# Attention with three score pairs, one accumulator bank, q by heads and keys placed by DMA

**Profiler page.** The page is one execution under the profiler, slowest core; times in us unless marked ns, Lnnn a source line. Parts: engine busy times, 40 slices in busy tenths (PEclk is TensorE's granted clock), DMA queues, the critical chain, the costliest instruction groups (busy, mean ns, idle before and its releaser), DMA issues.

```text
span 656.6 us, 16404 instructions; the slowest of 8 cores (653.2 to 656.6 us)
## 1 busy us (share of the span) xinstructions
PE 538.5 (82%) x5433; PEld 328.0 (50%) x5527; DVE 460.1 (70%) x1261; ACT 447.7 (68%) x643; POOL 339.8 (52%) x414
## 2 busy tenths in 40 slices
PE   0337699868788999999778888999999999999991
PEld 0334445634344555555455555555555555555540
DVE  2746663427877647778788864777778878888767
ACT  1212464634656645666687989999999899998944
POOL 5000460043425531311316569678779898998847
PEclk9999699979989999999998999999999999999996
DMA  8996657094006950000570033022151122211014
GB/s 190 187 143 193 190 74 112 2 60 38 1 2 118 76 69 2 1 1 1 106 197 2 1 92 88 19 66 65 35 146 50 65 66 98 66 57 41 3 34 160
DMA packets 39282, 47.90 MB, mean 73 GB/s; under 512 B 9856, under 2 KB 31360, under 8 KB 39008
## 3 DMA queue, kind: packets, MB, share of 16 engines
q0 software_dynamic: 15872, 14.14, 18.0%
q1 hardware_dynamic: 23328, 32.71, 16.8%
HBM read 50.37 MB, written 8.39 MB: 90 GB/s over the span
## 4 chain that ended last, share of the span: by engine, by line
PE 26%; ACT 9%; DVE 8%; issue 6%; POOL 2%; DVEq 0%; ACTq 0%; POOLq 0%
PE pair L1554 12%; ACT PT L1625 9%; PE pair L1572 5%; PE pair L1580 5%; PE pair L1539 2%; DVE xh L1730 1%; DVE Kn L1669 1%; DVE Kn L1670 1%; PE pair L1519 1%; DVE Ot L1710 1%; DVE VA L1674 1%; POOL wout L1442 1%; DVE st6o L1776 1%; PE pair L1515 0%; PE pair L1568 0%
## 5 line engine op out<-in xcount | busy, mean ns | idle before, releaser
L1625 ACT ACTIVATE PT<-pair 128x1024 bf16<-128x1024 f32 x288 | 281.0, 1021 | 27.8 <-PE pair L1554 23.5
L1572 PEld LDWEIGHTS pair<-VA,PT 128*128 128x128 bf16 x2304 | 108.3, 97 | 65.8 <-issue 2.0
L1554 PE MATMUL pair<-Q,Kn 128*128 128x512 bf16 x414 | 125.2, 380 | 12.1 <-ACT PT L1625 9.5
L1572 PE MATMUL pair<-VA,PT 128*128 128x65 bf16 x2304 | 116.8, 193 | 1.3 <-ACT PT L1625 0.6
L782 POOL TENSOR_TENSOR Vw<-Vtm,wt 128x516 bf16<-128x516 bf16 x36 | 38.0, 1060 | 69.9 <-PE pair L933 65.7
L1580 PE MATMUL pair<-wout,ycatT 128*128 128x512 bf16 x217 | 70.6, 379 | 2.8 <-DVE uT L1747 0.7
L1554 PEld LDWEIGHTS pair<-Q,Kn 128*128 128x128 bf16 x432 | 34.4, 97 | 36.5 <-issue 18.3
L1011 ACT ACTIVATE Cs<-Cst,Et 128x129 bf16<-128x129 f32 x128 | 40.8, 394 | 10.9 <-DVE Cst L1121 10.9
L1554 PE MATMUL pair<-Q,Kh 128*128 128x512 bf16 x140 | 41.7, 378 | 4.3 <-ACT PT L1625 3.2
L311 PE MATMUL pair<-uT,rope 128*128 128x512 bf16 (+1 forms) x156 | 35.5, 392 | 11.8 <-DVE uT L520 11.3
L1121 DVE SCALAR_TENSOR_TENSOR Cst<-Cst,Et,pair 128x129 f32<-128x129 f32 x136 | 38.0, 342 | 7.2 <-PE pair L923 7.2
(11 more groups left out here) (286 smaller groups left out, 1186.9 us busy)
## 6 DMA issues: line engine op xcount, KB each, us to landing
ycatT<-w_ada POOLq DMA_DIRECT2D x4, 1024.0 KB, 27.9
extra<-x SPq DMA_DIRECT2D x6, 512.0 KB, 8.0
Kh<-x SPq DMA_DIRECT2D x6, 512.0 KB, 10.3
uT<-x SPq DMA_DIRECT2D x12, 256.0 KB, 3.9
out<-uT SPq DMA_DIRECT2D x12, 256.0 KB, 2.5
xcT<-x SPq DMA_DIRECT2D x10, 256.0 KB, 3.4
out<-xcT SPq DMA_DIRECT2D x10, 256.0 KB, 2.4
qnT<-x SPq DMA_DIRECT2D x4, 512.0 KB, 4.0
```

The lines of the kernel that those rows point to most:

```text
L1554: m = eng.matmul(SC[g % 2][:, 512 * k:512 * k + 512], lhsT=KA[hp][a][:, kt * 128:kt * 128 + 128], rhs=Qp[P % 2][a][:], start=True, stop=True)
L1572: m = eng.matmul(ACC[a][:, t, 0:65], lhsT=PT[g % 3][:, k, 128 * t:128 * t + 128], rhs=VA[:, kt, 2 * hp + a, 0:65], start=False, stop=(kt = ...
L1625: eng.activation(out=PT[n % 3][:].rearrange("p k t -> p (k t)"), in_=SC[n % 2][:], func=AF.Exp, scale=ATT_SCALE).then_inc(a_exp, 1)
```

**Old kernel.**

| what | value |
|---|---|
| device time, median of 3 runs | 658.02 us (657.88 to 658.69) |
| span of the profiled execution, slowest core | 656.6 us (cores 653.2 to 656.6) |
| busy: TensorE, VectorE, ScalarE, GpSimd | 538.5, 460.1, 447.7, 339.8 us |
| 288 exponentials (L1625) | 281.0 us busy, 27.8 us idle before them, 23.5 of that until scores (L1554) |
| score products, keys of heads 2 to 7 (L1554) | 12.1 us idle before them, 9.5 of that until an exponential |
| exponentials between 400 us and the last (ends 628.6 us) | 219, 213.6 us busy, 16.0 us idle before them |
| exponentials between 320 and 400 us | 73 |
| VectorE tasks between 320 and 390 us | keys (L1669, L1670) 19.0 us, values (L1674) 11.3 us |
| one cast or product of q, 64 x 512 from PSUM | 0.68 to 0.69 us |
| output products (L1580) | 70.6 us busy |

**Reference program.**

```python
q = (rms_norm(q_a, g_qa) @ w_qb).reshape(b, t, H_A, DN_A + DR_A)
kv = (rms_norm(kv_a, g_kva) @ w_kvb).reshape(b, t, H_A, DN_A + DV_A)
...
s = jnp.einsum('bqhd,bkhd->bhqk', qn_i, kn) + jnp.einsum('bqhr,bkr->bhqk', qr_i, kr)
p = jax.nn.softmax(s.astype(jnp.float32) * scale, axis=-1).astype(v.dtype)
return jnp.einsum('bhqk,bkhd->bqhd', p, v)
...
hb = jax.nn.sigmoid(o_m) * h_cell.transpose(0, 2, 1, 3).reshape(b, t, W_B).astype(o_m.dtype)
hb = layer_norm(hb.reshape(b, t, H_B, DH_B)).reshape(b, t, W_B) * mh_g + skip * xc
y_a = att * jax.nn.silu(z_a)
y_b = hb * jax.nn.silu(z_m)
return jnp.concatenate([y_a, y_b], axis=-1) @ w_out
...
h_new = layer_norm(ALPHA * h + gate * y) * ln_g + ln_b
```

**Patch.** It has six parts, all in the attention section but for the first q:

- From step 72 (period 4) on, three score pairs and five buffers for exponentials, with the product three steps behind its score; before that two pairs and four buffers. The fifth buffer is the space of the key and value weights.
- One accumulator bank for all heads, started by its first product and no longer by a product of zeros; the first product of each head stands one step later. The end of a head is a reciprocal and two operations instead of a reciprocal and four.
- q is made by heads, 128 rows at once (64 plain, 32 rotary, 32 swapped), multiplied by one table whose first 64 rows are ones; one buffer for each head.
- Keys of a later period are taken from PSUM in one operation of 128 rows; two DMAs then put the halves in their places.
- The gated part of mix is one VectorE operation instead of two of GpSimd, and the skip part one GpSimd operation instead of four.
- From period 4 on all side tasks and both halves of the output projection use bank 7; before it three side banks are used in turn. Each engine has a list of its own, its tasks placed by fractions of a step. The two transposes share one task.

```diff
+                elif kind == "aq":
                     e.wait_ge(t_pj, g + 1)
...
-                    for i in range(4):
+                    e.wait_ge(p_one, 1)
+                    for i in range(2):
                         e.wait_ge(d_rope2[i], 16)
-                    for a in range(2):
-                        r = slice(64 * a, 64 * a + 64)
-                        m = eng.tensor_tensor(out=Q0[a][64:128, :], in0=bk[r, :], in1=rope2[r, 0:512], op=ALU.mult)
-                    m.then_inc(v_pj, 1)
+                    eng.tensor_tensor(out=Qh[f][:], in0=bk, in1=rope2[:, 0:512], op=ALU.mult).then_inc(v_pj, 1)
...
-    Qp = [Q0, [sbx(sa, "Q1%d" % a, [128, 512], BF16) for a in range(2)]]
...
-    PT = [sbx(sa, "PT%d" % i, [128, 2, 512], BF16) for i in range(3)]
+    PT = [sbx(sa, "PT%d" % i, [128, 2, 512], BF16)[:] for i in range(4)] + [wkv[:].rearrange("p i h n -> p i (h n)")]
...
+    On = tri_f[:].rearrange("p a (t n) -> p (a t) n", n=64)
...
-    SC = [pair[0], pair[1]]
-    ACC = [bank_of[4 + a][:, 0:264].rearrange("p (t n) -> p t n", n=66) for a in range(2)]
...
+    NS, DEEP = 288, 72
+    SC = [pair[0], pair[1], pair[2]]
+    ACC = bank_of[6][:, 0:264].rearrange("p (t n) -> p t n", n=66)
     OUT = bank_of[7]
...
+    def pair_no(g):
+        return g % 2 if g < DEEP else (g - DEEP) % 3
+
+    def slot_no(g):
+        return g % 4 if g < DEEP else (g - DEEP) % 5
+
+    def product_at(j):
+
+        lag = 2 if j < DEEP else 3
+        return j + lag + (1 if j % 9 == 0 else 0)
...
+    turn = [4, 5, 7]
+
+    def add(at, evac_at, *k):
+        n = len(aux)
+        aux.append(k)
+        if at < DEEP:
+            aux_bank.append(turn[sum(1 for b in aux_bank) % 3])
+        else:
+            aux_bank.append(7)
+        two = k[0] in ("q", "both")
+        put(pe, at, "aux", n, 0 if two else -1)
+        if two:
+            put(pe, at + (1 if at < DEEP else 0), "aux", n, 1)
+        put(ve, evac_at, "evac", n)
+
...
+    for g in range(NS):
+        put(pe, g, "score", g)
+        put(pe, product_at(g) + 0.1, "pv", g)
+        if g % 9 == 8:
+            h = g // 9
+            put(ve, product_at(g) + (0.9 if h % 2 == 0 else 0.95), "end", h)
+    K0 = ((0, 0.9), (1, 1.9), (2.2, 3.3), (2.3, 4.1), (6, 6.9))
+    KF = ((2.3, 2.9), (4, 4.9), (5, 5.9), (6, 6.9), (7, 7.9))
...
+        if P:
+            todo.append((4, 5.9, "q", P, 1) if shallow else (7, 7.9, "q", P, 1) if last else (5, 5.9, "q", P, 1))
+            todo.append((7, 8.9, "both", P - 1) if shallow else (5, 5.9, "both", P - 1) if last else (7, 8.0, "both", P - 1))
+        if not last:
+            todo.append((10, 11.95, "q", P + 1, 0) if shallow else (10, 10.9, "q", P + 1, 0))
+        else:
+            todo.append((10, 11.0, "mix", 15))
...
+            j = P - 4
+            for at, ks in ((12.3, (4, 5, 6)), (14.3, (7, 0)), (15.3, (1, 2)), (16.3, (3,))):
+                for k in ks:
+                    put(pe, p0 + at, "op", j, 0, k)
+            put(ve, p0 + 16.9, "oadd", j, 0)
+            for at, ks in (((18.3, (4, 5)), (19.3, (6, 7)), (20.3, (0,)), (21.3, (1, 2, 3))) if not last else
+                           ((17.3, (4, 5)), (18.3, (6, 7, 0)), (19.3, (1, 2, 3)))):
+                for k in ks:
+                    put(pe, p0 + at, "op", j, 1, k)
...
             for i in range(3):
-                for a in range(2):
-                    for lo in (64, 96):
-                        eng.dma_start(out=KA[i + 1][a][lo:lo + 32, :], in_=Kh[0][64:96, :]).then_inc(d_kn[i], 16)
+                for lo in (64, 96):
+                    eng.dma_start(out=KA[i + 1][1][lo:lo + 32, :], in_=Kh[0][64:96, :]).then_inc(d_kn[i], 16)
...
+            for i in range(3):
+                ka, kb = KA[i + 1]
+                e.wait_ge(v_aux, ano["k", i + 1, 4] + 1)
+                eng.dma_start(out=kb[0:64, :], in_=ka[64:128, :]).then_inc(d_ka[i], 16)
+                e.wait_ge(d_kn[i], 32)
+                e.wait_ge(d_ka[i], 16)
+                eng.dma_start(out=ka[64:128, :], in_=kb[64:128, :]).then_inc(d_kb[i], 16)
             e.wait_ge(t_aux, ano["v", 3, 4] + 1)
...
-            def mix1(c):
-                b, cc = c // 4 + 1, c % 4
-                cs = slice(c * 128, c * 128 + 128)
-                e.wait_ge(v_xh, c)
-                eng.tensor_scalar(out=xw, in0=OM[b][:, cc, :].rearrange("p (h n) -> p h n", n=128), scalar1=1.0, scalar2=1.0,
-                                  op0=ALU.mult, op1=ALU.add).then_inc(p_mx, 1)
-                e.wait_ge(p_mx, 3 * c + 1)
-                eng.tensor_tensor(out=xw, in0=xw, in1=ycatT[:, 4:8, cs], op=ALU.mult).then_inc(p_mx, 1)
+            e.wait_ge(p_set2, 2)
+            skip = vecs[:, V_SKIP:V_SKIP + 4].unsqueeze(2).to_broadcast([128, 4, 128])
...
-                e.wait_ge(v_aux, ano["mix", c - 1] + 1 if c else 0)
-                for h in range(4):
-                    m = eng.tensor_scalar(out=xs[:, h, :], in0=xcT[:, h, 256 + c * 128:384 + c * 128],
-                                          scalar1=vecs[:, V_SKIP + h:V_SKIP + h + 1], scalar2=1.0, op0=ALU.mult,
-                                          op1=ALU.mult)
-                m.then_inc(p_mx, 1)
+                if c:
+                    e.wait_ge(v_aux, both_no(c - 1, "mix") + 1)
+                eng.tensor_tensor(out=xs, in0=xcT[:, :, 256 + c * 128:384 + c * 128], in1=skip, op=ALU.mult).then_inc(p_ms, 1)
...
                 hp = P % 4
                 e.wait_ge(d_kr, 48)
                 if 1 <= P < 4:
-                    e.wait_ge(d_kn[P - 1], 64)
+                    e.wait_ge(d_ka[P - 1] if a else d_kb[P - 1], 16)
+                    e.wait_ge(d_kn[P - 1], 32)
                     e.wait_ge(v_aux, ano["k", P, 4] + 1)
                 if P:
-                    e.wait_ge(v_aux, ano["qr", P] + 1)
-                e.wait_ge(a_exp, g - 1)
+                    e.wait_ge(v_aux, ano["q", P, a] + 1)
+                if g >= DEEP:
+                    e.wait_ge(v_aux, side_banks + 1)
+                e.wait_ge(a_exp, one_before(scored, pair_no(g), g) + 1)
                 for k in range(2):
                     kt = 2 * s + k
-                    m = eng.matmul(SC[g % 2][:, 512 * k:512 * k + 512], lhsT=KA[hp][a][:, kt * 128:kt * 128 + 128],
-                                   rhs=Qp[P % 2][a][:], start=True, stop=True)
+                    m = eng.matmul(SC[pair_no(g)][:, 512 * k:512 * k + 512], lhsT=KA[hp][a][:, kt * 128:kt * 128 + 128],
+                                   rhs=Qh[a][:], start=True, stop=True)
                 m.then_inc(t_sc, 1)
...
             def product(g):
                 P, a, s = g // 18, (g % 18) // 9, g % 9
                 hp = P % 4
+                e.wait_ge(p_set2, 2)
                 if P < 4:
-                    e.wait_ge(v_aux, ano["v", P, 4] + 1)
-                    e.wait_ge(p_set2, 3)
+                    e.wait_ge(v_aux, ano["v", P, s // 2] + 1)
                 e.wait_ge(a_exp, g + 1)
-                if s == 0 and P:
-                    e.wait_ge(v_end, 2 * (2 * P + a) - 2)
-                if s == 0:
-                    eng.matmul(bank_of[4 + a][:, 0:264], lhsT=zero, rhs=finite, start=True, stop=False)
+                if s == 0 and g:
+                    e.wait_ge(v_end, 3 * (2 * P + a) - 1)
                 for k in range(2):
                     kt = 2 * s + k
                     for t in range(4):
-                        m = eng.matmul(ACC[a][:, t, 0:65], lhsT=PT[g % 3][:, k, 128 * t:128 * t + 128], rhs=VA[:, kt, 2 * hp + a, 0:65],
-                                       start=False, stop=(kt == NT - 1 and t == 3))
+                        m = eng.matmul(ACC[:, t, 0:65], lhsT=PT[slot_no(g)][:, k, 128 * t:128 * t + 128], rhs=VA[:, kt, 2 * hp + a, 0:65],
+                                       start=(kt == 0 and t == 0), stop=(kt == NT - 1 and t == 3))
                 m.then_inc(t_pv, 1)
...
-                    eng.tensor_copy(out=KA[hp][0][0:64, t0:t0 + N], in_=bk[0:64, 0:N])
-                    m = eng.tensor_copy(out=KA[hp][1][0:64, t0:t0 + N], in_=bk[64:128, 0:N])
+                    m = eng.tensor_copy(out=KA[hp][0][:, t0:t0 + N], in_=bk[:, 0:N])
...
-                elif kind == "qn":
-                    P = aux[i][1]
-                    e.wait_ge(t_sc, 18 * (P - 1))
-                    eng.tensor_copy(out=Qp[P % 2][0][0:64, :], in_=bk[0:64, :])
-                    m = eng.tensor_copy(out=Qp[P % 2][1][0:64, :], in_=bk[64:128, :])
-                elif kind == "qr":
-                    P = aux[i][1]
+                elif kind == "q":
+                    P, a = aux[i][1:]
                     qs = slice((P // 4) * 512, (P // 4) * 512 + 512)
-                    e.wait_ge(t_sc, 18 * (P - 1))
-                    for a in range(2):
-                        r = slice(64 * a, 64 * a + 64)
-                        m = eng.tensor_tensor(out=Qp[P % 2][a][64:128, :], in0=bk[r, :], in1=rope2[r, qs], op=ALU.mult)
-                elif kind == "y":
```

(96 more changed lines are left out.)

262 lines of the change are left out of this document (127 added, 135 removed).

**Effect.** New time over old: 1.0147, so slower.

The kernel became slower: 667.82 us (665.33 to 670.22, 4 runs) against 657.95 us (656.36 to 658.69), ratio 1.0147, 95% interval 1.0115 to 1.018.

What follows compares the result with a forecast made beforehand. Nothing bounds the attention alone: ScalarE and TensorE, both nearly full, hold each other up. Late periods 13 us and early steps 5 us give 18 us, 640 us; a sixth taken off makes 643 us, range 636 to 655.

Steps and rivals of the forecast that it cites:

- TensorE and ScalarE hold each other up, and a third pair takes the jitter away: Late periods: three pairs and a lag of three let ScalarE run on; 17.7 us in place of 18.8, 13 us.
- VectorE loses 9.5 us of keys, and the early steps gain 5 us: Early periods: one key cast of 128 rows for two saves VectorE 9.5 us; steps fall from 1.10 to 1.03, 5 us.
- The two DMAs of the keys may land late: Way to slower: the keys' two DMAs land after their period begins; no size of its own, slower overall had chance 0.09.
- bank 7 and the one accumulator make TensorE wait for VectorE: Way to slower: VectorE, 84% busy and in order; 32 head changes losing 0.8 us each, 26 us, 666 us; slower 0.09.
- The ends and q save 2 us a period, mix costs 0.7: VectorE, early periods: q and the ends of heads save some 2 us a period, the gated mix gives some 0.7 back.
- GpSimd's relief moves no end: GpSimd: its lighter work was said to move no end, so no gain was counted for it.
- The tail after the last exponential stays: End of the kernel: the stretch after the last exponential was said to stay, with no gain or loss.

**Why the prediction was wrong.**

Forecast was 643 us, faster. Measured were 667.8, slower by 1.5%. On one core (number 5 in both profiles), the twelve late periods of the attention, for which 13 us less was forecast, took 5.1 us more (231.3 against 226.2); the four early ones, forecast 5 us less, took 3.0 us more (83.8 against 80.8); and the stretch behind the last exponential, forecast unchanged, took 2.1 us more. A period is one pair of heads with 512 queries, 18 steps; from the fifth on, the output projection and the post norm run beside the attention.

**The main cause, in the late periods, is that VectorE's operations wait for GpSimd's.** With the new order of their lists, VectorE's last post-norm operation starts just behind one of GpSimd's residual operations and takes 1.75 us against 0.74 before; others of VectorE's operations that read SBUF grow as well, 4.7 us a period in all. VectorE comes late to the ends of heads, and TensorE waits for the one accumulator bank, 14.2 us at ten heads. With the post-norm operation cut to 4 elements per partition it still took 1.2 to 1.3 us, ending 20 to 26 ns after GpSimd's operation, and the kernel took 655.8 us. With GpSimd's residual operations cut to a few elements, the same VectorE instructions fell to 0.74 us and less, the late periods to 16.3 to 17.2 us (the last one 19.2), and the cores from 660.5-663.8 to 635.5-638.9 us, some 25 us; the same cut in the kernel before brought about 4 us. The single accumulator and the one bank for all side tasks were still in place in that run, so they do not hold the late periods when VectorE comes in time. A run with the side tasks in banks of their own and two score pairs took 685.7 us; since it changed both, it does not settle what the bank alone costs. The Trainium skill, "SBUF — State Buffer", section "Who interferes with whom", says it as a rule: a VectorE instruction with two SBUF inputs contends with a GpSimd instruction that reads SBUF, and of the forms that take the shared port pair the later one is blocked fully, not slowed. By that rule, the trace agrees in the main: the last post-norm operation, one with two inputs, pays; the head's product from PSUM (425 ns) and q from PSUM (688 ns) never do. It differs in one place: in the kernel before, the same post-norm operation ran beside GpSimd's power operation on 128x4 elements in SBUF (1.02 us) and still took 0.74 us, so that one holds VectorE up not at all or only briefly, and here the measurement decides.

**The second cause is one wait in period 0, about 9 us.** The keys of the next head pair are now put in place by two DMAs, one behind the other. The first was issued while 3 MB of loads were under way and landed after 16.5 us, the others after 3.0 to 3.3; TensorE stood 12.0 us. With these loads issued behind the first keys, and the multiplications that need them moved back, the kernel took 658.6 us, a ratio of 1.001 (0.9969 to 1.005) to the kernel before. With the loads moved alone it gained nothing, since GpSimd waited 19.6 us in period 1 and the gated norm of the mLSTM output (mix) behind it. The Trainium skill, "DMA: Bandwidth & Descriptors", section "Issuing engines are not separate DMA queues", says that DMAs run on the same 16 DMA engines and interleave whatever engine issued them. The trace agrees as far as it goes: the late key DMA was in SyncE's queue, 2 of the 3 MB in GpSimd's. Which of the three loads delayed it most stays open.

Step by step, the prediction said:

- *TensorE and ScalarE hold each other up, and a third pair takes the jitter away: 17.7 us for each late period, 13 us in all.* The mechanism was right, and the term failed: it left VectorE out of these periods and took its operations as no longer than before. Periods 4 and 5, where no post norm runs yet, are 16.3 and 16.8 us (before 19.5 and 18.6). Periods 8 to 14 were 19.2 to 20.7 us, with VectorE busy about 18 us of each 20; with GpSimd's residual work cut they were 16.9 to 17.2.
- *VectorE loses 9.5 us of keys, and the early steps gain 5 us.* Right in the size of the casts: key casts between 320 and 400 us took 9.3 us, before 19.0, and periods 1 and 2 fell from 20.8 to 17.9 and 18.5. But most of it was given back: mix's 16 operations of one form (xh) took 14.2 us there, a mean of 948 ns each against 342 before, since two in each of periods 1 and 2 waited out a 2.1 us multiplication of the output weights on GpSimd. Period 0, which rose from 21.4 to 29.6, was left out of view.
- *The two DMAs of the keys may land late.* This was named as a way to slower and got no price, and this step failed too: their landing was never read against what else is in the queues at that time. The profile of the kernel before has the DMA engines full from 320 to 340 us, 232 GB/s, with the three loads landing after 14.4 to 21.3 us.
- *Or bank 7 and the one accumulator make TensorE wait for VectorE at 32 head changes, 0.8 us each, 666 us in all.* The wait came, at ten heads and 14.2 us in place of 26. That 666 lies near the measured 667.8 is luck: it left out the 12.0 us wait for the keys and a part of the gain did not come.
- *The ends and q save 2 us a period, mix costs 0.7.* Failed but for q, whose products save 1.4 us: durations of other operations, or of the same one in another place, were taken as fixed. The end of a head is 0.17 + 0.425 + 0.717 = 1.31 us in place of 0.17 + 4 x 0.277 = 1.28, since its second operation now reads both inputs from SBUF; mix's gated part on VectorE is 1.14 in the late periods, and the four xh operations, with no change to them, 3.0 in place of 2.4.
- *GpSimd's relief moves no end.* It looked at GpSimd's load alone. What counted is when it works: its lists moved against VectorE's.
- *The tail after the last exponential stays.* It grew by 2.1 us, which stays open. Period 15 before it cost 23.8 us in place of 18.3. There the first product of a head waited 3.4 us for the accumulator, behind VectorE's two 1.75 us operations and one of mix with the same 1.75.

**What to carry to other kernels.**

A DMA that moves a tile within SBUF can be short, 3.0 to 3.3 us for 288 KB here, and beside 3 MB of loads took 16.5: read what is in flight at its time, and give a wait that used to be a cast a price by the worst landing in that stretch. Moving work between VectorE and GpSimd, or only their lists in time, can change the length of both engines' SBUF operations; price a VectorE operation with two SBUF inputs by its collided length (here 1.75 us against 0.74) wherever GpSimd is mostly busy with large SBUF operations, and look whether it can read PSUM instead, as those that did never grew here. When a load is moved back, look for its first user and for what stands behind that user in the same in-order list.

**What the runs showed of the hardware that was not expected.**

- A VectorE operation on 4 elements per partition took 1.2 to 1.3 us beside GpSimd's residual sum, and 0.21 us with nothing beside it.
- Not only operations with two SBUF inputs paid. The operation xh, 128x128 with one such input, 334 ns alone, took up to 2183 ns and ended about 0.08 us after GpSimd's operation. The batch-norm statistics of 128x128, which also read SBUF, took 278 ns in both kernels.
- It goes both ways. GpSimd's own operations grew too: its first residual operation took 0.77 us on average in the kernel before between 460 and 600 us, and 1.17 to 1.20 in the kernel after. In the kernel before, VectorE's post-norm operation mostly started while GpSimd ran its short power operation, came ahead of the residual sum and stayed at 0.74 us, and GpSimd's sum behind it took 1.65 to 1.72:

```profile
470.68 1.40 DVE L1765 SCALAR_TENSOR_TENSOR uT<-uT,mvo 128x512 f32<-128x512 f32 x2
```

```profile
470.55 1.02 POOL L1429 TENSOR_TENSOR mvm<-mvm,half 128x4 f32<-128x4 f32 x1
471.55 1.67 POOL L1459 TENSOR_TENSOR xcT<-xcT,kvnT 128x512 f32<-128x512 f32 x1
```

- TensorE's long pause came with a lower clock: the granted clock was 0.76 from 340 to 360 us, so a part of that stretch was at 1.2 in place of 2.4 GHz, with TensorE idle until 346.94; the kernel before had 0.91 there. Period 15 shows it again: behind the 3.4 us pause the granted clock was 0.67 from 620 to 624 us, and two score products took 1.04 us together, where they take 0.59 at full clock.
